# Ordering the middle experts by token count, and 64-row blocks for the smaller half of them

**Profile.** The page is one execution under the profiler, slowest core; times in us unless marked ns, Lnnn a source line. Parts: engine busy times, 40 slices in busy tenths (PEclk is TensorE's granted clock), DMA queues, the critical chain, the costliest instruction groups (busy, mean ns, idle before and its releaser), DMA issues.

```text
span 1562.1 us, 22575 instructions
## 1 busy us (share of the span) xinstructions
PE 1506.6 (96%) x8449; PEld 1179.3 (75%) x8449; DVE 1380.6 (88%) x1074; ACT 1006.1 (64%) x820; POOL 225.0 (14%) x236
## 2 busy tenths in 40 slices
PE   4999999998899999999999999999999999999996
PEld 2674468756688888888888888888888888888873
DVE  6888577487999999999999999999999999999997
ACT  4332433344577777777777777777777777777772
POOL 3343031000011111111111111111111111110061
PEclk9999999997999999999999999999999999999998
DMA  9788020216799999999999999999999999999992
GB/s 362 266 303 333 25 96 30 73 68 239 261 378 404 382 388 386 380 384 400 384 387 389 390 387 388 381 384 383 398 393 394 382 383 393 380 379 395 375 377 110
DMA packets 89144, 507.16 MB, mean 325 GB/s; under 512 B 11248, under 2 KB 12576, under 8 KB 37760
## 3 DMA queue, kind: packets, MB, share of 16 engines
q1 hardware_dynamic: 74256, 454.11, 74.3%
q0 software_dynamic: 9104, 34.08, 6.2%
q10 hardware_dynamic: 5728, 18.18, 2.9%
HBM read 477.51 MB, written 28.84 MB: 324 GB/s over the span
## 4 chain that ended last, share of the span: by engine, by line
PE 91%; DVE 5%; DMA 1%; ACT 1%; issue 1%; POOL 0%; SPq 0%; DVEq 0%; POOLq 0%; ACTq 0%
PE ps L2326 67%; PE ps L2342 2%; PE ps L1366 2%; PE ps L2305 2%; PE ps L1438 2%; PE ps L1352 2%; PE ps L1358 2%; PE ps L1355 2%; PE ps L1265 1%; DMA Wt<-in_ada_w 1%; PE ps L1360 1%; PE ps L2383 1%; PE ps L2315 1%; PE ps L2232 1%; PE ps L2249 1%
## 5 line engine op out<-in xcount | busy, mean ns | idle before, releaser
L1622 DVE TENSOR_TENSOR w_lo<-w_raw,w_hi 128x2048 fp32r<-128x2048 f32 x384 | 865.3, 2289 | 63.0 <-ACT w_hi L1616 59.2
L1616 ACT ACTIVATE w_hi<-w_raw 128x2048 fp32r<-128x2048 f32 x384 | 736.3, 1919 | 273.4 <-PE ps L2326 273.4
L2326 PE MATMUL ps<-w_hi,xTh 128*128 128x512 f32 x1024 | 406.2, 397 | 4.1 <-DVE xTl L2062 2.2
L2326 PE MATMUL ps<-w_lo,xTh 128*128 128x512 f32 x1024 | 400.0, 391 | 0.0
L2326 PE MATMUL ps<-w_hi,xTl 128*128 128x512 f32 x1024 | 275.0, 391 | 0.0
L2326 PEld LDWEIGHTS ps<-w_hi,xTh 128*128 128x128 f32 x1024 | 192.9, 188 | 51.2 <-issue 7.5
L2326 PEld LDWEIGHTS ps<-w_hi,xTl 128*128 128x128 f32 x1024 | 192.9, 188 | 40.5
L2326 PEld LDWEIGHTS ps<-w_lo,xTh 128*128 128x128 f32 x1024 | 192.8, 188 | 38.0
L2326 PE MATMUL ps<-w_hi,aTh 128*128 128x512 f32 x512 | 202.6, 396 | 0.0
L2326 PE MATMUL ps<-w_lo,aTh 128*128 128x512 f32 x512 | 199.5, 390 | 0.0
L1664 POOL TENSOR_TENSOR carried<-iotaE 128x1 f32<-128x1 f32 x64 | 27.9, 436 | 992.6 <-PE ps L2305 870.1
(11 more groups left out here) (425 smaller groups left out, 1590.6 us busy)
## 6 DMA issues: line engine op xcount, KB each, us to landing
w_raw<-in_moe_w_gu SPq DMA_DIRECT2D x256, 1024.0 KB, 6.6
w_raw<-in_moe_w_down SPq DMA_DIRECT2D x128, 1024.0 KB, 7.4
y_rows<-R ACTq DMA_DIRECT2D x30, 512.0 KB, 7.6
Wt<-in_ada_w SPq DMA_DIRECT2D x10, 1024.0 KB, 4.8
y_rows<-Wt POOLq DMA_DIRECT2D x1, 8704.0 KB, 24.6
Wt<-in_ada_w SPq DMA_DIRECT2D x16, 512.0 KB, 11.7
Wt<-in_w_in SPq DMA_DIRECT2D x4, 2048.0 KB, 9.7
R<-in_ada_w SPq DMA_DIRECT2D x6, 1024.0 KB, 8.3
```

What stands on the lines that cost most here:

```text
L1616: nc.scalar.activation(w_hi[:, at[-1] % HI_SLOTS, :], w_raw[:, at[-1] % RAW_SLOTS, :], ACT.Copy).then_inc(hi_rdy, 1)
L1622: nc.vector.tensor_tensor(w_lo[:, s, :], w_raw[:, s, :], w_hi[:, at[-1] % HI_SLOTS, :].bitcast(F32), ALU.subtract).then_inc(lo_rdy, 1)
L2326: ins = mm(ps[:, bank0 + c, :], x[:, k, :], w[:, 512 * (banks * i + c):512 * (banks * i + c) + 512], start=(first and i == 0 and x is xh a ...
```

**Timings so far.**

| what | value |
|---|---|
| median of three runs | 1565.62 us (1563.85 to 1565.75) |
| span of the profiled execution | 1562.1 us |
| PE busy | 1506.6 us (96%) |
| DVE busy | 1380.6 us (88%) |
| ACT busy | 1006.1 us (64%) |
| POOL busy | 225.0 us (14%) |
| chain that ended last, share of PE | 91% |
| mean granted TensorE clock | 0.987 |
| HBM read, written | 477.51 MB, 28.84 MB |

**Computes.**

```python
def moe_ffn(h, router_w, router_b, w_gu, b_gu, w_down, b_down):
    logits = _f32(xf @ router_w + router_b)            # xf: 512 x 1024, 32 experts
    top_v, top_i = lax.top_k(logits, TOP_K)            # TOP_K = 4
    gates = jax.nn.softmax(top_v, axis=-1)
    ...
    def expert_block(args):
        x_blk, e = args
        gu = x_blk @ w_gu[e] + b_gu[e]                 # 1024 x 2048
        gate = jnp.minimum(gu[:, :D_FF], SWIGLU_LIMIT)
        up = jnp.clip(gu[:, D_FF:], -SWIGLU_LIMIT, SWIGLU_LIMIT)
        act = (up + 1.0) * (gate * jax.nn.sigmoid(SWIGLU_ALPHA * gate))
        return act @ w_down[e] + b_down[e]             # 1024 x 1024
    ...
    y = jnp.zeros((N, D), h.dtype).at[stok].add(yb[dest] * sg[:, None].astype(h.dtype))
```

**Modification.** Experts 0, 1, 30 and 31 keep their places. The 28 between are ranked by token count on the chip. The 14 with fewer tokens take the even steps from 2 to 28, the other 14 the odd steps; the expert of each step is read from a table by the queues that load weights and gather rows. In an even step the block has 64 rows: the high parts of the turned rows stand in columns 0 to 63 of one stationary tile, the low parts in columns 64 to 127, and both meet w_hi and w_lo, in 8 matmuls a chunk and not 12. The upper and lower half of the result are then added, laid out as 128 partitions of 512 numbers, before the activation. The down product of such a block keeps its three passes. A small expert with over 64 tokens gets its further rows in an extra block. The rows of the row store that a 64-row block doesn't write are zeroed early, beside the zeroing that was there.

```diff
-MAXOV = 15
+MAXOV = 17
+SLO, SHI = 2, E - 2
+SMALLS = (SHI - SLO) // 2
+SB = BLK // 2
...
+            pool.dma_start(y_d[SLO * BLK:SHI * BLK, :].rearrange("(b w p) d -> w p b d", w=2, p=SB)[1],
+                           zero_src[0:SB].unsqueeze(1).to_broadcast([SB, SHI - SLO, D])).then_inc(y_zero, 16)
...
+            sp.wait_ge(ids_rdy, 1)
             with sp.Fori(1, E // 2) as m:
+                ids = [expert_at(sp, 2 * m + i) for i in (-1, 0, 1)]
                 for s in range(2):
                     for c in range(CHUNKS):
-                        load(sp, 2 * m + s if c < KT else 2 * m + (s - 1), c, lap(m, s, c))
+                        load(sp, ids[s + 1] if c < KT else ids[s], c, lap(m, s, c))
...
+            def move_parts(gu_end):
+                wait_used(act, gu_end)
+                mv = halves_of(sig_b)
+                s_.activation(mv[0:SB], ps[SB:P, 0:4:2, :], ACT.Copy).then_inc(moved, 1)
+                s_.activation(mv[SB:P], ps[0:SB, 1:4:2, :], ACT.Copy).then_inc(moved, 1)
+
+            def sigmoid_small(i):
+                act.wait_ge(sum_rdy, i)
+                s_.activation(sig_b[:, 0:512], act_b[:, 0:512], ACT.Sigmoid, scale=ALPHA).then_inc(sig_rdy, 1)
...
+            def order_keys():
+                v.scalar_tensor_tensor(out=keys[0:E], in0=total_e[0:E], scalar=float(E), in1=iotaE[0:E],
+                                       op0=ALU.mult, op1=ALU.add)
+                link(v.scalar_tensor_tensor(out=key[0:E], in0=total_c, scalar=float(E), in1=key_c[0:E],
+                                            op0=ALU.mult, op1=ALU.add))
+                link(v.tensor_scalar(below[0:E], keys[0:E, SLO:SHI], key[0:E], None, ALU.is_lt))
+                link(v.tensor_reduce(place_c[0:E, 0:1], below[0:E], AX_X, ALU.add))
...
+            def block_counts():
+                link(v.tensor_scalar(small_r, small_p, float(SB), None, ALU.mult))
+                link(v.scalar_tensor_tensor(out=extra_r, in0=total_e, scalar=float(SB + 1), in1=small_r,
+                                            op0=ALU.is_ge, op1=ALU.mult))
+                link(v.tensor_tensor(extra_r, total_e, extra_r, ALU.add))
+                link(v.tensor_scalar(ovf[:], extra_r, float(BLK + 1), None, ALU.is_ge))
...
+            def sums_small(i, gu_end):
+                mv, both_ = halves_of(sig_b), halves_of(act_b)
+                wait_used(dve, gu_end)
+                dve.wait_ge(moved, 2 * i)
+                v.tensor_tensor(both_[0:SB], ps[0:SB, 0:4:2, :], mv[0:SB], ALU.add)
+                v.tensor_tensor(both_[SB:P], ps[SB:P, 1:4:2, :], mv[SB:P], ALU.add).then_inc(sum_rdy, 1)
+
+            def swiglu_small(n, i):
+                gate, up_ = act_b[:, 0:512], act_b[:, 512:1024]
+                dve.wait_ge(sum_rdy, i)
+                v.tensor_scalar(up_, up_, 1.0 - LIMIT, 1.0 + LIMIT, ALU.max, ALU.min).then_inc(up_rdy, 1)
+                dve.wait_ge(sig_rdy, n + 1)
+                dve.wait_ge(up_rdy, n + 1)
+                v.scalar_tensor_tensor(out=up_, in0=sig_b[:, 0:512], scalar=sat[:, 0:1], in1=up_, op0=ALU.min,
+                                       op1=ALU.mult).then_inc(half_rdy, 1)
+                dve.wait_ge(half_rdy, n + 1)
+                v.scalar_tensor_tensor(out=gate, in0=gate, scalar=LIMIT, in1=up_, op0=ALU.min,
+                                       op1=ALU.mult).then_inc(act_rdy, 1)
...
+            order_steps()
+            split_lo(dve, place(0, 0))
+            order_ids()
+            block_counts()
+            x_lo(0)
...
-            def step(n, where, before, done=0, side=0):
-                swiglu(n - 1, before(KT - 1))
-                x_lo(n)
+            def step(n, where, before, done=0, side=0, small=False, smalls=None):
+                was_small = smalls is not None
+                if was_small:
+                    sums_small(smalls, before(KT - 1))
+                    x_lo(n, small)
+                    swiglu_small(n - 1, smalls)
+                else:
+                    swiglu(n - 1, before(KT - 1))
+                    x_lo(n, small)
...
+            def both_parts(at, k):
+                wait_made(pe, lo_rdy, at)
+                for c in range(4):
+                    cols_ = slice(512 * c, 512 * c + 512)
+                    mm(ps[:, c, :], xTh[:, k, :], w_hi[:, at[-1] % HI_SLOTS, cols_], start=False, stop=False)
+                    ins = mm(ps[:, c, :], xTh[:, k, :], w_lo[:, at[-1] % RAW_SLOTS, cols_], start=False, stop=(k == KT - 1))
+                ins.then_inc(w_used, 1)
...
+                if small:
+                    for m in range(4):
+                        q, i = m // 2, m % 2
+                        ins = nc.tensor.transpose(
+                            ps[:, 4, :].rearrange("p (h m t) -> p m h t", h=2, m=4)[:, m],
+                            act_b[:, 2 * P * q + i:2 * P * (q + 1):2], ident[:])
```

More of the change, by code:

```diff
@@ L219, in build @@
         row_of = sb("row_of", [P, 2, TT * TOPK], U32)
+        idI = sb("idI", [P, E], I32)
+        key_c = sb("key_c", [P, 1])
+        id_c = sb("id_c", [P, 1], BF16)
+        key = sb("key", [P, 1])
+        place_c = sb("place_c", [P, 3])
+        small_c = sb("small_c", [P, 1], BF16)
         early = ExitStack()
@@ L316, in build @@
         pick = Rc(19832, 19832 + TT * TOPK * E).rearrange("p (m e) -> p m e", e=E)
+        cmp = Rc(13312, 13312 + MAXOV * E).rearrange("p (j e) -> p j e", e=E)
+        keys = Rc(13888, 13888 + E)
+        below = Rc(13920, 13920 + SHI - SLO)
+        small_r = Rc(13952, 13952 + E)
+        extra_r = Rc(13984, 13984 + E)
+        at_step_oh = Rc(14016, 14016 + HALF).bitcast(BF16)
+        both = Rc(14048, 14048 + TT * TOPK)
         iotaL = Rc(14336, 14336 + BLK)
@@ L437, in build @@
         up_rdy = sem("up_rdy")
+        moved = sem("moved")
+        sum_rdy = sem("sum_rdy")
+        order_rdy = sem("order_rdy")
+        ids_rdy = sem("ids_rdy")
         half_rdy = sem("half_rdy")
         sel_rdy = sem("sel_rdy")
-        bias_one = sem("bias_one")
+        bias_low = sem("bias_low")
         bias_hi = sem("bias_hi")
-        bias_lo = sem("bias_lo")
         gm_rdy = sem("gm_rdy")
@@ L1543, in build @@
         sig_b, act_b = Rc(11264, 12288), Rc(12288, 13312)
+        halves_of = lambda buf: buf.rearrange("p (w c) -> p w c", w=2)
+        is_small = lambda n: SLO <= n < SHI and n % 2 == 0
+        smalls_to = lambda n: (n - SLO) // 2 + 1
+        total_e = ps[:, 7, TT * E:TT * E + E]
+        total_c = ps[0:E, 7, (TT + 1) * E:(TT + 1) * E + 1]
+        small_p = ps[:, 7, (TT + 2) * E:(TT + 3) * E]
+        ids_p = ps[0:1, 7, (TT + 3) * E:(TT + 4) * E]
         ysb = [Rc(15360, 16384), Rc(16384, 17408)]
@@ L1690, in _ @@
             pool.wait_ge(tok_rdy, 2)
-            with pool.Fori(1, E // 2) as m:
+            pool.wait_ge(ids_rdy, 1)
+            with pool.Fori(SLO // 2, SHI // 2) as m:
                 for s in range(2):
-                    gather(2 * m + s, s, 1)
+                    gather(2 * m + s, s, 1, expert_at(pool, 2 * m + s), BLK if s else SB)
+            for n in range(SHI, E):
+                gather(n, n % 2, 1, n)
             def rows(t, which, ks, sem_in):
@@ L1721, in _ @@
                 with pool.Fori(0, ov) as j:
-                    gather(E + j, 0, 0)
+                    gather(E + j, 0, 0, E + j)
                 pool.wait_ge(y_out[0], 16 * (E // 2 - 1) + 16 * ov)
@@ L1774, in sigmoid, with y_store @@
                               ).then_inc(sig_rdy, 1)
-            def y_store(n, s, dn_end, stored, count=None):
+            def y_store(n, s, dn_end, stored, count=None, block=None, rows=BLK):
                 wait_used(act, dn_end)
@@ L1781, in y_store @@
                 act.wait_ge(y_ev, n + 1 if count is None else count)
-                act.dma_start(y_d[bass.ds(n * BLK, BLK), :], ysb[s]).then_inc(y_out[s], 16)
+                first = n * BLK if block is None else block * BLK
+                act.dma_start(y_d[bass.ds(first, rows), :], ysb[s][0:rows, :]).then_inc(y_out[s], 16)
             act.wait_ge(p_mm, TT)
@@ L1802, in y_keep, with step @@
                 s_.activation(y_tail[i].rearrange("p (b c) -> p b c", b=2), ps[:, 6:8, :], ACT.Copy).then_inc(y_last, 1)
-            def step(n, s, where, before, yn, stored):
-                sigmoid(n - 1, before(KT - 1))
-                xt_evac(n, n)
+            def step(n, s, where, before, yn, stored, e, ye=None, small=False, smalls=None, y_small=False):
+                was_small = smalls is not None
+                if was_small:
+                    move_parts(before(KT - 1))
+                    xt_evac(n, e, small)
+                    sigmoid_small(smalls)
+                else:
+                    sigmoid(n - 1, before(KT - 1))
+                    xt_evac(n, e, small)
                 for c in range(EARLY if yn is None else 0, 4):
@@ L1817, in _ @@
             at_step = lambda n: lambda c: place(n, c)
-            step(1, 1, at_step(1), at_step(0), None, None)
```

(107 more changed lines are left out.)

103 lines of the change are left out of this document (72 added, 31 removed).

**Predicted.** VectorE and the weight transfers were taken to limit a pair of steps to 68 us, from 70. 1565.6 us less 28 us in 14 pairs plus 3 us for the ordering gave 1540.6, predicted as 1540 us, range 1520 to 1566.

**Effect.** The edit saved 1.7% of the run time.

| what | before | after |
|---|---|---|
| median | 1565.68 us (4 runs) | 1538.53 us (4 runs, 1537.72 to 1540.28) |
| ratio to before | | 0.9825, 95% interval 0.9811 to 0.9839 |
| span of the profiled execution | 1562.1 us | 1538.6 us |
| mean granted TensorE clock | 0.987 | 0.972 |
| time of one pair of steps in the loop | 70.36 us | 68.26 us |

The kernel became 27.2 us faster. A pair is a small step (64 rows) and the large one (128 rows) behind it. The executions with a trace are the fastest one of before and the slowest of after (1563.85 and 1540.28 us), so sums of trace times have to meet 23.5 us, the difference of their spans, and not 27.2. The page of the kernel after: busy times, the chain that ended last, and two of its groups.

What follows compares the result with a forecast made beforehand.

Steps and rivals of the forecast that it cites:

- What a pair gives: Expert stage loop: a small and a large step fall from 70 to 68 us, 28 us back in 14 pairs.
- the 7.7 us a pair saved on TensorE: Small step's gate-up: 32 dropped w_hi passes, 7.2 us, with shorter turns about 7.7; TensorE alone would reach 62.3 us a pair.
- VectorE needs 66.7 us of a pair: VectorE in the loop: 33.6 us for the large step and 33.1 us for the smaller one, so 66.7 us a pair.
- TensorE's wait of 1 to 2 us: After a small gate-up: the longer chain of moves, sums, sigmoid and product makes TensorE wait 1 to 2 us.
- The weights' bound of 66 to 69 us a pair: Weight transfers: about 26.7 MB a pair, 68.9 us at 388 GB/s or 66 us at 405 GB/s.
- the 405 that had been taken as reached: DMA rate in GB/s that another stretch of the kernel reached, giving 66 us a pair for the weights.
- 3 us for the ordering ahead of the first step: Ahead of the pairs: some twenty small VectorE ops of about 0.2 us, most beside the first chunks, 3 us on the path.
- The zeros cost nothing: The 7.3 MB of added zeros fall where the DMA rests, at 24 GB/s, and add no time.
- The way to a slower kernel: Behind the stage: a smaller expert over 64 tokens adds a serial extra block, about 1640 us; slower was given 0.23.
- the 1640 us put on it: Time with an extra block: 12 MB of weights (32 us at 388 GB/s), its chain and a second gather of rows.

**Why the prediction was right, and where its terms were off.**

The prediction was 1540 us, and the kernel took 1538.53 us (before: 1565.68 us). The main cause is the one that it named: in 14 of 32 steps TensorE multiplies 8 and not 12 times in each of eight chunks. With the four matmuls a chunk put back, and all else of the 64-row blocks kept, the kernel took 1569.25 us and a pair of steps (a 64-row one and the 128-row one behind it) 70.39 us, as before the change; so the shorter VectorE work and the fewer rows gathered and stored gave no gain over the kernel before. With the order by token count alone, and blocks of 128 rows everywhere, it took 1575.46 us. That the total came within 2 us is partly luck, as the terms below show.

- **What a pair gives.** Foreseen was 70 us to 68, 28 us in 14 pairs. Measured: 70.36 to 68.26 us in the loop, and 29.4 us over the 14 pairs of the traces.
- **That the 7.7 us a pair saved on TensorE can't be kept, since VectorE needs 66.7 us of a pair.** That the gain is capped by VectorE held; the size of the cap did not. VectorE works almost without a gap for 45 of the 68.26 us, and there it sets the pace: with one VectorE sum of 1.23 us left out, the kernel took 1500.51 us. In the other 23 us TensorE sets the pace, and VectorE idles 3.3 us in all. The 66.7 is the sum of the single durations (66.75 us in the trace), but ops that follow each other overlap a little (eight w_lo take 17.79 us, not 8 x 2.288 = 18.3), so VectorE is busy for 64.98 us of the pair. The Trainium skill, VectorE: DVE Perf Modes, section "The TRN2 errata — SBUF-src ops pay a fixed extra latency per instruction", gives a float32 add of two tensors 2291 ns for 2048 elements. The trace agrees: 2288 ns for w_lo.
- **TensorE's wait of 1 to 2 us, taken as a cost on top of VectorE's 66.7 us.** This step failed in its reason. TensorE does wait, 1.05 and 1.39 us, but while it waits VectorE works, so the wait is part of VectorE's time and adds nothing to it. What adds is the clock behind it: in 12 of the 14 pairs the granted clock falls to 0.50, which is 1.2 GHz, and the first chunk takes 4.41 us for 2.85. With three useless matmuls in the wait the clock stayed at 1.00, a pair took 66.70 us and the kernel 1520.32 us. So 18.2 us of the possible gain were lost to the clock. The prediction had no word of the clock; its 68 us came out because another cost of like size stood in its place. That 66.70 meets the foreseen 66.7 is chance as well: VectorE was busy for 64.71 us of it. The Trainium skill, TensorE: Matmul & The Clock Gate, section "Part 1: The HAM clock gate", has these two levels, and 426.7 ns between the starts of matmuls of 512 columns at the lower one. By that, the trace agrees: 0.43 us. At the upper level it states 215.7 ns; here it is 0.23 us, with weights loaded for each.
- **The weights' bound of 66 to 69 us a pair.** It didn't bind. With one VectorE sum left out a pair took 65.33 us, and the transfers moved 400 to 415 GB/s over windows of 100 us, up to more than the 405 that had been taken as reached.
- **3 us for the ordering ahead of the first step.** The first block's turned rows come off the matmul banks at 389.80 us for 387.47, 2.3 us later. Only 0.7 us of that is the ordering. The other 1.6 us are there at 224 us, long before it runs, in a stretch that the change doesn't touch: the clock is down to 0.50 for longer (0.56 for 0.71 in the mean from 216 to 220 us, 0.59 for 0.86 from 220 to 224). All six kernels measured with the added store of zeros show it, and why stays open. The larger part of the ordering's cost was left out: the small ops beside the first chunks aren't free. Twelve of them, 2.5 us in all, stand between two w_lo (eight had stood ahead of the step before), and the first step took 35.53 us for 31.79, 3.7 us more; the other 1.2 weren't taken apart. So the ordering took 4.4 us, not 3. And all 28 middle steps now add the bias with eight small matmuls and not four, 0.24 us a step where TensorE sets the pace; with the order alone that was 6.7 us. In the pair's 68.26 us it is contained.
- **The zeros cost nothing.** The store of 7.3 MB raised the traffic from 24 to 219 GB/s between 156 and 200 us and took 63.0 us to land. TensorE's work up to 216 us stands where it stood (the last group starts at 215.99 us for 215.95). Whether the 1.6 us behind it have to do with the store isn't shown.
- **The way to a slower kernel, an expert of the smaller half with over 64 tokens.** It didn't happen with this input: 14 and 18 blocks ran, 32 in all. How dear such a block is wasn't tried, and the 1640 us put on it was no sum of named terms: its weights were 32 of the 100 us.

The account of the two traces: 29.4 us in the pairs, less 3.7 in the first step, 0.7 ahead of it and 1.6 in the stretch at 216 us, is 23.4 us, against 23.5 between the spans. The medians lie 27.2 us apart; the 3.6 us more are within what executions of one kernel differ by (1563.08 to 1569.89 us in thirteen of the kernel before).

**What to carry to other kernels.**

Where TensorE is busy 100%, the DMA engines 98% and VectorE 93% of a stage, a cut on the first soon meets the second: 7.2 us of matmuls a pair gave 2.1 us, and the next microsecond lay on VectorE. Where two kinds of step alternate, add up each engine's work stretch by stretch and not only over the whole period: here VectorE set the pace for 45 us and TensorE for 23, so the pair took longer than either engine's own sum. Count a wait of TensorE only where the engine that it waits for isn't already in the sum. Then look at the granted clock in windows of 1 us behind each new wait: a wait that costs nothing itself can slow the work behind it, and there a filler as long as the wait, and no longer, pays (2.74 us of it gained 18.2 us in all, 3.60 us only 6.6). Last, add up the traces' own terms over the whole span before calling an account closed: here a sum of two terms (29.4 - 2.3) would have met the medians' 27.2 by chance, with 3.7 us of the first step missing.

**What the runs showed of the hardware that wasn't expected.**

- Two gaps of 1.05 and 1.39 us, with bias matmuls of 32 rows between them, were followed by 3 to 4 us at 1.2 GHz in the pair shown and in 12 of the 14 pairs, and the mean granted clock of the kernel went from 0.987 to 0.972. In the first two pairs gaps of the same size were followed by none. With one VectorE sum left out, and one gap of 1.16 us in their place, the windows of 100 us from 500 to 1400 us all show 1.00.
- The transfers moved 400 to 415 GB/s over windows of 100 us in the kernel with one VectorE sum left out, nearly all of it read from HBM. The Trainium skill, DMA: Bandwidth & Descriptors, section "Where 436 GB/s comes from", states about 358 GB/s as the HBM limit of one core and 435 GB/s as the fabric's ceiling, with 425 measured on 16 MB. This core, alone on the chip, passed the first figure, and there the measurement decides; it stayed below the other two.
- A VectorE add over 64 partitions takes as long as one over 128: 1.21 to 1.23 us for 1024 elements in either shape. An op on 128 partitions of 512 elements takes 0.68 us.
